# The last 512 output columns taken token tile by token tile, and the first tile's router logits and shared gate ahead of the second tile's

## The diff under test

In the last iteration of `out`, TensorE takes the columns in the order of units 0, 2, 1, 3: all 512 columns of token tile 0, then those of tile 1. VectorE takes the statistics of each tile by itself, and normalizes tile 0 before it evacuates units 1 and 3. TensorE then turns tile 0, takes its logits and its shared gate, and only then turns tile 1 and takes the same of it. In that iteration VectorE splits the last unit before it evacuates unit 3 of the iteration before. The shared up projection signals its first tile by itself (`s_shgu`). The copies of the turned tiles, the turned rows and their split are put in another order on ScalarE and VectorE, `h_lo` of tile 1 behind the first selection. The job tables move from ahead of the shared accumulation into the first quad. The banks that the turned tiles go to are ordered anew, and `job_table` lies elsewhere. The core of the diff:

```diff
-        tok_bank = y_bank + swing
+        tok_bank = y_bank[2:] + swing + y_bank
@@ stream (ScalarE, VectorE)
                         if j >= 3:
+                            if s["name"] == "out" and isinstance(i, int) and i == LAST_OUT:
+                                evacuate(s["name"], i - 1, 3, Unit(s["base"], s["len"], i - 1, 3))
                             evacuate(s["name"], i, j - 3, Unit(s["base"], s["len"], i, j - 3))
+                        elif s["name"] == "out" and isinstance(i, int) and i == LAST_OUT and j == 2:
+                            pass
+        LAST_OUT = KT // 4 - 1
+        last_order = (0, 2, 1, 3)
@@ ScalarE
-            for n in range(0, 8, 2):
-                ...
+            root(0)
+            for n in range(3):
+                take_tokens(n)
+            root(1)
+            take_tokens(3)
+            turn_rows(0)
+            round_rows(0)
+            turn_rows(1)
+            for n in (4, 6):
+                take_tokens(n)
             act.wait_ge(s_logit, 1)
             nc.scalar.activation(scores[:, :, :], swing[0][:, 0:TT * E].rearrange("p (a e) -> p a e", a=TT),
                                  ACT.Sigmoid).then_inc(s_score, 1)
+            round_rows(1)
             for tt in range(TT):
-                act.wait_ge(s_unit, 2)
+                act.wait_ge(s_unit if tt else s_shgu, tt + 1)
@@ VectorE
+            def normalize(tt):
+                dve.wait_ge(s_stats, 7 + tt)
+                ...
+            last_out(2)
+            normalize(0)
+            last_out(1)
+            last_out(3)
+            normalize(1)
+            leave_rows(0)
             weights_of_tokens()
             select_quad(0, False)
+            leave_rows(1)
             ...
             weights_of_slots(0)
-            count_jobs()
-            job_tables()
             ...
@@ VectorE, quad
                 product(2 * q, 0)
-                if not is_first(q):
+                if is_first(q):
+                    count_jobs()
+                    job_tables()
+                else:
@@ TensorE
-                    with pe.Fori(1, s["n"]) as i:
+                    with pe.Fori(1, s["n"] - (name == "out")) as i:
+            def last_columns(j):
+                r, tt = j // 2 * 2, j % 2
+                ...
+                pe.wait_ge(s_lo, units - 2 + r)
+                for b in range(2):
+                    pe.wait_ge(s_ev[b], units // 2 - 3 + j // 2)
+                for t in range(KT):
+                    ...
+                ins.then_inc(s_mm, 1)
+            for j in last_order:
+                last_columns(j)
+            turn_tokens(0)
+            pe.wait_ge(s_tokact, 4)
+            pe.wait_ge(s_rw, 16)
+            logits(0)
+            pe.wait_ge(s_w[0], 16)
+            for r in range(2):
+                pe.wait_ge(s_ev[r], units // 2)
+            shared_in(0, 0)
+            turn_tokens(1)
+            pe.wait_ge(s_tokact, 6)
+            pe.wait_ge(s_tokdve, 2)
+            logits(1).then_inc(s_logit, 1)
+            shared_in(0, 1).then_inc(s_unit, 1)
             ...
-            shared_in(1)
+            pe.wait_ge(s_w[1], 16)
+            shared_in(1, 0).then_inc(s_shgu, 1)
+            shared_in(1, 1).then_inc(s_unit, 1)
```

More of the change, by code:

```diff
@@ L151, in build @@
         rw = at("rw", [P, KT, E], F32, 198.5)
-        job_table = at("job_table", [P, MAX_JOBS, E], F32, 128)
+        job_table = at("job_table", [P, MAX_JOBS, E], F32, 136)
         xt = at("xt", [P, KT, TOK], F32, 160)
@@ L237, in build @@
                   "s_counted", "s_tab", "s_bias"))
-        s_tokturn, s_shsig, s_shhid, s_shturn, s_shht, s_shd, s_shacc = map(sem, (
-            "s_tokturn", "s_shsig", "s_shhid", "s_shturn", "s_shht", "s_shd", "s_shacc"))
+        s_tokturn, s_shgu, s_shsig, s_shhid, s_shturn, s_shht, s_shd, s_shacc = map(sem, (
+            "s_tokturn", "s_shgu", "s_shsig", "s_shhid", "s_shturn", "s_shht", "s_shd", "s_shacc"))
         s_w = [sem(f"s_w{r}") for r in range(RING)]
@@ L317, in wide_out, with stream @@
             return [ps_s[1], ps_t][u.bank][:, :].rearrange("p (h a c) -> p h a c", h=2, a=2)
-        def stream(eng, per_unit, evacuate, after, before_last):
+        def stream(eng, per_unit, evacuate, after):
             prev = None
@@ L342, in stream @@
                         body(i)
+                elif s["name"] == "out":
+                    with eng.Fori(1, s["n"] - 1) as i:
+                        body(i)
+                    body(s["n"] - 1)
                 else:
@@ L681, in after, with root, turn_rows, take_tokens @@
                                              ACT.Copy).then_inc(s_mhi, 1)
-            stream(act, split, evacuate, after, lambda: None)
+            stream(act, split, evacuate, after)
             act.dma_start(rw[:, :, :], router_w[0].rearrange("(p t) e -> p t e", p=P)).then_inc(s_rw, 16)
-            act.wait_ge(s_var, 1)
-            nc.scalar.activation(std, var_eps, ACT.Sqrt).then_inc(s_std, 1)
-            for n in range(0, 8, 2):
+            def root(tt):
+                act.wait_ge(s_var, tt + 1)
+                nc.scalar.activation(std[:, tt:tt + 1], var_eps[:, tt:tt + 1], ACT.Sqrt).then_inc(s_std, 1)
+            def turn_rows(tt):
+                act.wait_ge(s_shifted[tt], 1)
+                nc.scalar.activation(h_turn[:, tt, :].rearrange("p (t q) -> p t q", t=KT),
+                                     acc[:, tt, :].rearrange("p (q t) -> p t q", t=KT), ACT.Copy).then_inc(s_hturn, 1)
+            def take_tokens(n):
                 act.wait_ge(s_tokturn, n + 1)
@@ L691, in _, with round_rows @@
                 nc.scalar.activation(xt[:, t:t + 4, tt * P:(tt + 1) * P],
[L692 to L696, removed]
+                                     tok_bank[n].rearrange("p (t c) -> p t c", t=4), ACT.Copy).then_inc(s_tokact, 1)
+            def round_rows(tt):
                 act.wait_ge(s_hturn, tt + 1)
                 nc.scalar.activation(h_hi[:, tt, :], h_turn[:, tt, :], ACT.Copy).then_inc(s_hhi, 1)
+            root(0)
[8 more added lines that the diff above has]
+                take_tokens(n)
             act.wait_ge(s_logit, 1)
@@ L773, in _ @@
             for tt in range(TT):
-                act.wait_ge(s_var, tt + 2)
+                act.wait_ge(s_var, tt + 3)
                 nc.scalar.activation(std[:, tt:tt + 1], var_eps[:, tt:tt + 1], ACT.Sqrt).then_inc(s_std, 1)
@@ L804, in evacuate @@
             def evacuate(name, i, j, u):
-                dve.wait_ge(s_mm, u.n + 1)
+                last = name == "out" and isinstance(i, int) and i == LAST_OUT
+                dve.wait_ge(s_mm, u.n - j + last_order.index(j) + 1 if last else u.n + 1)
                 ps = ps_proj[u.bank]
@@ L866, in evacuate @@
                 elif name == "out":
-                    if j == 0 and isinstance(i, int):
+                    if isinstance(i, int) and i == 0 and j == 0:
                         dve.wait_ge(s_xr, 16)
@@ L872, in evacuate @@
                                                    op0=ALU.mult, op1=ALU.add).then_inc(s_osum, 1)
-                    dve.wait_ge(s_osum, 4 * i + j + 1)
+                    dve.wait_ge(s_osum, 4 * i + (last_order.index(j) if last else j) + 1)
                     nc.vector.tensor_tensor(cols, sums[:, 2 * P:4 * P], cols, ALU.add).then_inc(s_ev[u.bank], 1)
-                    if j == 3:
+                    if last and j >= 2:
+                        dve.wait_ge(s_ev[0], units // 2)
+                        if j == 3:
+                            dve.wait_ge(s_ev[1], units // 2)
+                        nc.vector.bn_stats(stats[:, j % 2, i, :], acc[:, j % 2, 512 * i:512 * i + 512]).then_inc(s_stats, 1)
+                    elif not last and j == 3:
                         for r in range(2):
@@ L996, in after @@
                                                 ALU.subtract).then_inc(s_mlo, 1)
-            stream(dve, split, evacuate, after, lambda: None)
             def step(ins, k=1):
@@ L1009, in batch @@
                 dve.wait_ge(s_dve, dve_done(k))
[L1012 to L1019, removed]
+            stream(dve, split, evacuate, after)
+            def normalize(tt):
+                dve.wait_ge(s_stats, 7 + tt)
+                step(nc.vector.bn_aggr(mean_var[:, tt, :], stats[:, tt, :, :]))
+                nc.vector.tensor_scalar(var_eps[:, tt:tt + 1], mean_var[:, tt, 1:2], LN_EPS, None,
+                                        ALU.add).then_inc(s_var, 1)
+                dve.wait_ge(s_std, tt + 1)
+                step(nc.vector.reciprocal(rstd[:, tt:tt + 1], std[:, tt:tt + 1]))
+                dve.wait_ge(s_lnp, 32)
                 step(nc.vector.scalar_tensor_tensor(out=acc[:, tt, :], in0=acc[:, tt, :], scalar=mean_var[:, tt, 0:1],
@@ L1023, in _, with last_out, leave_rows @@
                                                in1=ln_b[:, :], op0=ALU.mult, op1=ALU.add).then_inc(s_shifted[tt], 1)
[L1025 to L1030, removed]
+            def last_out(j):
```

(49 more changed lines are left out.)

## What the kernel has to compute

```python
mix = token_mixer(x, ...)                    # ends with  merged @ w_out   (256x2048 by 2048x2048)
x = layer_norm(alpha * x + mix, ln1_g, ln1_b)
# moe(x):
logits = h @ router_w                        # 2048 -> 64 experts
scores = sigmoid(logits); choice = scores + router_bias
# the best 4 of 8 groups, then the best 8 experts; weights = scores / sum * 2.5
y = sum over chosen experts of w * ((silu(h @ w_gate[e]) * (h @ w_up[e])) @ w_down[e])
shared = (silu(h @ ws_gate) * (h @ ws_up)) @ ws_down
x = layer_norm(alpha * x + y + shared, ln2_g, ln2_b)
```

## The kernel as it stood

| | before |
|---|---|
| median of 3 runs | 2363.4 us |
| lowest, highest | 2358.62, 2374.63 us |
| profiled execution, its own time | 2350.49 us |
| its span in the trace | 2348.6 us |
| PE busy (share of the span) | 2236.7 us (95%) |
| DVE busy | 1050.2 us (45%) |
| ACT busy | 692.1 us (29%) |
| HBM read | 640.34 MB |

### Its profile

How to read it: one execution, slowest core, us unless ns; L and a number is a source line. 1 busy time by engine, 2 the same in 40 slices (tenths; PEclk the granted TensorE clock), 3 DMA queues, 4 the chain that set the end, 5 groups by cost and what they waited for, 6 DMA issues and landing times.

```text
span 2348.6 us, 34618 instructions
## 1 busy us (share of the span) xinstructions
PE 2236.7 (95%) x14214; PEld 1722.1 (73%) x14214; DVE 1050.2 (45%) x1306; ACT 692.1 (29%) x766; POOL 59.9 (3%) x58
## 2 busy tenths in 40 slices
PE   6999999999999999999889999999999999999984
PEld 5888888888888888888778666666666666666652
DVE  4444559996575666666553222222222222211224
ACT  3434543434444444444322111111111111111110
POOL 0000000000000000000100000000000000000001
PEclk8999999999999999999998999999999999999987
DMA  6565455555355556555762899999999999999970
GB/s 217 184 200 184 135 170 184 190 182 173 118 172 183 184 179 208 184 181 183 245 238 94 361 421 422 422 422 419 417 413 411 417 413 414 414 413 415 416 322 37
DMA packets 250475, 643.35 MB, mean 274 GB/s; under 512 B 5111, under 2 KB 185335, under 8 KB 198060
## 3 DMA queue, kind: packets, MB, share of 16 engines
q1 hardware_dynamic: 249344, 635.46, 71.2%
q0 software_dynamic: 880, 6.32, 0.7%
q10 hardware_dynamic: 188, 0.68, 0.1%
HBM read 640.34 MB, written 2.10 MB: 274 GB/s over the span
## 4 chain that ended last, share of the span: by engine, by line
PE 92%; DVE 4%; issue 2%; ACT 1%; DMA 1%; DVEq 0%; POOL 0%; SPq 0%; ACTq 0%; POOLq 0%
PE ps_proj L1292 21%; PE ps_proj L1479 19%; PE ps_proj L1293 11%; PE ps_s L1511 10%; PE ps_t L1527 6%; PE ps_t L1434 6%; PE ps_s L1284 3%; PE ps_proj L1284 3%; PE ps_t L1272 2%; PE ps_s L1272 2%; PE ps_s L1285 1%; PE ps_proj L1285 1%; PE ps_proj L1405 1%; PE ps_t L1273 1%; PE ps_s L1273 1%
## 5 line engine op out<-in xcount | busy, mean ns | idle before, releaser
L1292 PE MATMUL ps_proj<-x_both,w_both 128*128 128x512 f32 x2176 | 763.2, 395 | 21.6 <-DVE w_both L801 11.3
L1293 PE MATMUL ps_proj<-x_both,w_both 128*128 128x256 f32 x2176 | 609.5, 280 | 0.0
L801 DVE TENSOR_TENSOR w_both<-raw,w_both 128x2048 fp32r<-128x2048 f32 x200 | 479.8, 2400 | 216.2 <-ACT w_both L574 215.8
L1292 PEld LDWEIGHTS ps_proj<-x_both,w_both 128*128 128x128 f32 x2176 | 409.7, 188 | 115.3 <-issue 14.2
L1479 PE MATMUL ps_proj<-ring,xt 128*64 128x256 f32 x4224 | 462.7, 380 | 0.9 <-issue 0.9
L1479 PEld LDWEIGHTS ps_proj<-ring,xt 128*64 128x64 f32 x4224 | 307.3, 137 | 164.5 <-issue 20.6
L1293 PEld LDWEIGHTS ps_proj<-x_both,w_both 128*128 128x128 f32 x2176 | 412.6, 190 | 0.1
L574 ACT ACTIVATE w_both<-raw 128x2048 fp32r<-128x2048 f32 x200 | 380.5, 1908 | 104.4 <-PE ps_proj L1293 37.3
L1511 PE MATMUL ps_s<-ring,ht 128*64 128x512 f32 x1056 | 233.9, 595 | 1.1 <-issue 1.0
L1137 DVE TENSOR_TENSOR y_lo<-ps_s,y_hi 128x1024 fp32r<-128x1024 f32 x66 | 77.7, 1219 | 244.2 <-ACT y_hi L733 244.2
L1129 DVE SCALAR_TENSOR_TENSOR hidden<-ps_proj,slot_w,gate_sig 128x256 f32<-128x256 f32 x33 | 16.0, 484 | 363.7 <-ACT gate_sig L715 337.0
(11 more groups left out here) (258 smaller groups left out, 2093.0 us busy)
## 6 DMA issues: line engine op xcount, KB each, us to landing
raw<-in_w_in_dram SPq DMA_DIRECT2D x80, 2048.0 KB, 8.5
ring<-in_w_gate_dram SPq DMA_DIRECT2D x64, 2048.0 KB, 12.8
ring<-in_w_up_dram SPq DMA_DIRECT2D x64, 2048.0 KB, 15.9
ring<-in_w_down_dram SPq DMA_DIRECT2D x64, 2048.0 KB, 9.7
raw<-in_w_branch_dram SPq DMA_DIRECT2D x12, 2048.0 KB, 7.9
raw<-in_w_out_dram SPq DMA_DIRECT2D x8, 2048.0 KB, 8.1
ring<-in_w_gate_dram SPq DMA_DIRECT2D x4, 1024.0 KB, 11.6
ring<-in_w_up_dram SPq DMA_DIRECT2D x4, 1024.0 KB, 14.8
```

What stands on the lines that cost most here:

```text
L801: nc.vector.tensor_tensor(tiles(w_lo, u, w), raw_half(u, w), tiles(w_hi, u, w).bitcast(F32), ALU.subtract).then_inc(s_lo, 1)
L1292: pe.matmul(sums[:, :], hi[:, t, :], x_both[:, :, t, :], start=(t == 0), stop=False)
L1293: ins = pe.matmul(sums[:, 0:TOK], lo[:, t, :], x_hi[:, t, :], start=False, stop=(t == KT - 1))
```

## Timing with the edit

The edit saved 0.57% of the run time.

| | before | after |
|---|---|---|
| median of 21 runs each | 2361.9 us | 2349.92 us |
| lowest, highest | 2344.05, 2375.55 | 2337.22, 2355.82 us |
| ratio after / before | | 0.9943, 95% interval 0.992 to 0.9965 |
| profiled execution, own time | 2350.49 us | 2341.92 us |
| its span | 2348.6 us | 2340.1 us |

The kernel became faster by 0.57%, which is 13 us of 2361.9 (8 to 19 by the interval). The two traces differ by 8.5 us.

The account below looks back on a forecast made before the run. One chain through several engines was taken to set the time, TensorE waiting for VectorE's normalization. 45.4 - 27.7 - 1.7 + 0.9 gave about 17 us, less 2 for the clock: 2348 us, between 2336 and 2361.

Parts of the forecast that it names:

- sum of about 17 us: Last output matmul to second shared projection, plus first experts' path: 45.4 - 27.7 - 1.7 + 0.9 us gained.
- 2 taken off for the clock: Deducted from the summed gain of about 17 us, for a clock that dips again in the copies.
- TensorE waits for both tiles' normalization, and tile 1's can go under tile 0's logits and gate: After the output columns: TensorE waits from 1214.3 to 1227.9 us; tile 1's normalization, 4.7 us, would be hidden.
- Tile 0's columns come first, so that its normalization hides under tile 1's: Last output iteration: VectorE normalizes tile 0 while TensorE still works on tile 1; no separate size given.
- The second pair of weight tiles comes too late, a stall of about 1.7 us: Last output columns: weights wanted 5.5 us earlier, split ends near 1199 us, evacuation follows; TensorE stalls about 1.7 us.
- Logits 6.5 us and gate 13.9 us, at full clock: Behind the output columns: logits fall from 11.58 us at half clock to 6.5; gate takes 13.9, like the up projection.
- 27.7 in my sum: Last output matmul to second shared projection, after: transposes 4.7, logits 6.5, gate 13.9, counts 1.1, copies 1.5 us.
- The routing still hides: Routing, 5 us from logits to choice, ending at 1248.5 us before, still hides under tile 1's gate.
- The job tables, 0.9 us: Ahead of the first experts: the job tables leave their path, gaining 0.9 us.
- The other side: Experts' stage: DMA at 417 GB/s already limits, new weight waits return the gain, stall stays; about 2366 us.

## Afterwards

### Why the prediction was right, and which terms were off

The prediction was 2348 us, from a sum of about 17 us and 2 taken off for the clock; 2349.92 us was measured, a gain of 13 us by the ratio (8 to 19), and the traces show 10.6 us up to the first expert gate. That the time came within 2 us is partly luck: the 15 us that were forecast and the 10.6 of the traces lie both within 8 to 19, and the terms below are off by up to 4 us. The main cause of the measured gain is that TensorE stands idle for less time behind the output projection: from the last output matmul to the first logits 16.5 us passed before the change, for transposes and waits for VectorE's normalization, and 5.6 us after (2.9 for tile 0, 2.7 for tile 1). With tile 0's logits and shared gate no longer put ahead of tile 1's transposes, and the rest of the change kept, the kernel took 1.0007 of the time before (0.9987 to 1.0027), and with the copies of tile 1 moved forward as well, so that they hold nothing up, 1.0019 (0.9996 to 1.0041): that placing is what the gain hangs on. It saves in two ways. Between single executions with and without it, the same otherwise but for the order of the copies, TensorE's transposes and waits became 6.3 us shorter and logits and gate, through more of them at full clock, 5.1 us.

Point by point:

- *TensorE waits for both tiles' normalization, and tile 1's can go under tile 0's logits and gate.* Right. Tile 1's two passes ran from 1222.2 to 1227.0 us, tile 0's logits and gate from 1222.5 to 1236.6.
- *Tile 0's columns come first, so that its normalization hides under tile 1's.* It does hide (done at 1215.6 us, the columns end at 1219.6), but the gain doesn't need it. With the old column order and the rest of the change the kernel took 0.9963 of the time before (0.9935 to 0.9991), no different within the intervals from 0.9943 for the whole change, and its stretch from the last output iteration to the shared up projection took 52.15 us against 57.69. Tile 0's normalization was done only 1.84 us after the columns ended there.
- *The second pair of weight tiles comes too late, a stall of about 1.7 us.* The stall was 1.93 us, and right in kind. What I let it cost was too little: the output iteration took 26.21 us instead of 22.07, as the matmuls behind the stall ran at half clock (1.2 of 2.4 GHz) for nearly 4 us (mean granted clock 0.64 from 1200 to 1204 us, 1.00 being the full one).
- *Logits 6.5 us and gate 13.9 us, at full clock.* Mis-sized. The prediction had the logits before (11.58 us) at half clock, but they began at full clock (1.00 from 1228 to 1232 us, 0.67 from 1232 to 1236), so full clock could take less off them. Logits took 8.6 us (4.82 and 3.76) and the gate 16.2 (9.27 and 6.96): tile 0's share was partly at half clock, 0.52 from 1228 to 1232 us. At full clock the logits take 3.76 to 3.79 us a tile, so 7.6 and not 6.5. The stretch behind the columns took 31.5 us against 27.7 in my sum. The 2 us taken off for the clock were too few: about 2.1 us of half clock in the columns (26.21 less the 22.15 us of the old column order and the stall) and 3.3 in tile 0's logits and gate (14.09 us, against 10.75 at full clock).
- *The clock.* Before against after, it explains 3 us of the gain, not more: logits and gate took 28.85 us before and 25.86 after, and the output columns gave about 2.1 of that back. With the stall filled by eight extra matmuls logits and gate took 22.53 us. The Trainium skill ("TensorE: Matmul & The Clock Gate", section "HAM oscillation — how this bites in real kernels") has it that waits between bursts of matmuls, in its case longer ones than here, bring the clock down and that the burst behind them pays; the traces agree only in part: half clock stood behind the 1.93 us idle here and behind 1.82 us in one more execution, and full clock behind the same stall in two others.
- *The routing still hides.* Right: it ended at 1248.3 us, tile 1's gate at 1250.0.
- *The job tables, 0.9 us.* Right: 38.93 us before from the shared up projection to the first expert gate, 38.06 after, and 38.91 with the tables alone put back (one execution each).
- *The other side: DMA is the limit in the experts' stage and takes the gain back.* It didn't. TensorE was busy for 786.43 of 800 us there (785.95 before) at 417 GB/s in both, and no wait for weights appeared.

What stays open: whether the half clock in tile 0's logits and gate follows from the stall in the columns. Of the four executions with tile 0's work put first, the two with the stall showed it, the two without it (old column order, or stall filled) did not; these are single executions. Whether the old column order is faster also in time wasn't resolved: the two ratios can't be told apart, and for the filled stall there is one time, 2337.48 us.

### What to carry to other kernels

When an engine waits for a chain that has to run once for each of two tiles, look for work of the first tile that needs nothing of the second, and put it ahead of the second tile's first instruction; here that alone was worth 9.6 to 13 us of a stretch of 65 to 67 us, about half of it waiting and half a clock that stayed up for longer. Reordering the producer so that the first tile is done earlier is a separate step with a price of its own: check what it wants earlier (here a weight split) and whether the first tile would have been ready soon enough without it. A short stall of TensorE is to be counted with what the clock may do behind it: in the worst execution here a stall of 1.9 us cost 4.1 us.

### What the runs showed of the hardware

The granted clock didn't follow from the length of a gap alone. Four executions, of kernels with the same TensorE program up to that point, had the same stall in the output columns (1.82 to 1.93 us idle): in two the matmuls behind it fell to half clock (iteration 26.2 us), in two they didn't (24.4 and 24.7 us). It was the same ahead of tile 0's transposes with the old column order: in one execution a gap of 1.84 us was followed by no fall, in another, with the same program up to there, a gap of 1.85 us by half clock from about 1.1 us behind it on (the second eight transposes took 1.85 us, against 1.07). The Trainium skill ("TensorE: Matmul & The Clock Gate", section "What's actually happening") says that the number of slow matmuls at a kernel's start differs from run to run of one kernel; these executions show such a difference in mid-kernel, behind a short gap. So a single trace doesn't price such a stall to better than the 2 us that it varies by.
